# A layer's gate products woven among its value and query projections, and the second norm's sums placed later

### What does this kernel compute?

```python
def attn_shortconv_mixer(h, w_in, q_g, k_g, conv_w, w_out, tables):
    proj = h @ w_in  # (B,S,2304): q 512 | k 128 | v 128 | gate_b 512 | gate_c 512 | conv_in 512
    q, k, v, gate_b, gate_c, conv_in = jnp.split(proj, splits, axis=-1)
    q = apply_axial_rope(rmsnorm(q.reshape(B, S, N_Q_HEADS, HEAD_DIM), q_g), tables)
    k = apply_axial_rope(rmsnorm(k.reshape(B, S, N_KV_HEADS, HEAD_DIM), k_g), tables)
    attn_out = gqa_block_attention(q, k, v)                    # (B,S,512)
    conv_out = gate_b * dwconv3(gate_c * conv_in, conv_w)       # (B,S,512)
    return jnp.concatenate([attn_out, conv_out], axis=-1) @ w_out

# in reference(), for each layer
        h = rmsnorm(x, g[0])
        mix = ...                       # the mixer above in even layers
        x = x + rmsnorm(mix, g[1])
        y = conv_ffn(rmsnorm(x, g[2]), ffn_w_up[i], ffn_conv_w[i], ffn_w_down[i])
        x = x + rmsnorm(y, g[3])
```

### What does the change do?

In every chunk c, the gate product of tile t-1 now stands right after the `z` products of tile t, and the query of tile t after that; in the version before, all four gate products of a chunk stood behind its last `z` (and query). The weights of the gate (`cg`) are now asked for ahead of the chunk's query weights. `s2` of tile 0 moves from behind `o` (1,6) to behind `o` (2,2), and `s2` of tile 1 from ahead of `o` (2,7) to behind it. Nothing is computed that was not computed before.

In layer 2 the lead already does `z` (0,0), `z` (0,1) and the four queries of tile 1. Its fill list began `z` (0,2), `z` (0,3), `gb` (0,0); it now begins `gb` (0,0), `z` (0,2), `gb` (0,1). In layer 0 it begins `z` (0,0), `q` (1,0), `z` (0,1), `gb` (0,0).

```diff
 def fill_items(li):
-    out = [("z", 0, 0), ("q", 1, 0), ("z", 0, 1), ("q", 1, 1), ("z", 0, 2), ("q", 1, 2), ("z", 0, 3), ("q", 1, 3)]
-    out = [it for it in out if it not in LEAD_ITEMS[li]] + [("gb", 0, t) for t in range(4)]
-    out += [("z", 1, t) for t in range(4)] + [("gb", 1, t) for t in range(4)]
-    for c in (2, 3):
+    out = []
+    for c in range(4):
         for t in range(4):
-            out += [("z", c, t), ("q", c, t)]
-        out += [("gb", c, t) for t in range(4)]
+            out.append(("z", c, t))
+            if t:
+                out.append(("gb", c, t - 1))
+            if c != 1:
+                out.append(("q", c or 1, t))
+        out.append(("gb", c, 3))
+    out = [it for it in out if it not in LEAD_ITEMS[li]]
     out += [("o", 0, d) for d in range(8)] + [("o", 1, 0), ("s1", 0)] + [("o", 1, d) for d in range(1, 7)]
-    out += [("s2", 0), ("o", 1, 7), ("o", 2, 0), ("s1", 1)] + [("o", 2, d) for d in range(1, 7)]
-    out += [("s2", 1), ("o", 2, 7)]
+    out += [("o", 1, 7), ("o", 2, 0), ("s1", 1), ("o", 2, 1), ("o", 2, 2), ("s2", 0)]
+    out += [("o", 2, d) for d in range(3, 8)] + [("s2", 1)]
     return out
...
             for c in range(4):
                 out.append((("cz", li, c), "w_in", e, 6144 + 2048 * c, 2048))
+                out.append((("cg", li, c), "w_in", e, 14336 + 1024 * c, 1024))
                 if c > 1:
                     out += [(("q01", li, c), "w_in", e, 2048, 2048), (("q23", li, c), "w_in", e, 4096, 2048)]
-                out.append((("cg", li, c), "w_in", e, 14336 + 1024 * c, 1024))
```

### What does the profiler show before the change?

How to read it: one execution, slowest core, us unless ns; L and a number is a source line. 1 busy time by engine, 2 the same in 40 slices (tenths; PEclk the granted TensorE clock), 3 DMA queues, 4 the chain that set the end, 5 groups by cost and what they waited for, 6 DMA issues and landing times.

```text
span 3032.7 us, 44060 instructions; the slowest of 8 cores (3019.4 to 3032.7 us)
## 1 busy us (share of the span) xinstructions
PE 2849.6 (94%) x18520; PEld 1602.7 (53%) x18520; DVE 1909.9 (63%) x2431; ACT 1694.1 (56%) x2209; POOL 1320.7 (44%) x1184
## 2 busy tenths in 40 slices
PE   4999988999999999999978999899999999999998
PEld 1333323666665665666633333256666666566665
DVE  4556655838678584847554565767484867858283
ACT  3677775536555555545446777745455655554343
POOL 4302364617455362525252124575362744635152
PEclk8999999999999999999999999999999999999999
DMA  6211323667566564666612022247574655657685
GB/s 164 44 18 32 63 35 63 107 110 114 96 100 111 87 113 80 109 112 105 114 40 49 11 53 49 42 77 123 98 121 84 113 92 100 109 95 143 108 147 104
DMA packets 74742, 268.12 MB, mean 88 GB/s; under 512 B 7984, under 2 KB 9136, under 8 KB 74544
## 3 DMA queue, kind: packets, MB, share of 16 engines
q0 software_dynamic: 61632, 241.20, 47.6%
q1 hardware_dynamic: 12912, 24.10, 2.6%
HBM read 498.05 MB, written 8.39 MB: 167 GB/s over the span
## 4 chain that ended last, share of the span: by engine, by line
PE 69%; DVE 18%; ACT 6%; POOL 3%; DMA 2%; issue 2%; SPq 0%; DVEq 0%; ACTq 0%; POOLq 0%
PE ps L253 69%; DVE tmp L267 8%; DVE hT L267 3%; DVE at L267 2%; ACT tmp L258 1%; ACT pt L259 1%; DMA xT<-xT 1%; DMA w<-w_up 1%; POOL xT L263 1%; POOL at L263 1%; ACT L259 1%; ACT ps L259 1%; DVE ev L267 1%; ACT ps L258 1%; DVE hf L279 1%
## 5 line engine op out<-in xcount | busy, mean ns | idle before, releaser
L253 PE MATMUL ps<-hT,w 128*128 128x344 bf16 (+3 forms) x9536 | 1537.0, 319 | 40.3 <-DVE tmp L267 10.5
L253 PEld LDWEIGHTS ps<-hT,w 128*128 128x128 bf16 x9536 | 916.3, 98 | 627.6 <-issue 54.9
L267 DVE SCALAR_TENSOR_TENSOR tmp<-ps,prm,tmp 128x682 f32<-128x682 f32 (+4 forms) x1056 | 968.4, 927 | 372.7 <-ACT tmp L258 352.7
L258 ACT ACTIVATE tmp<-ps,prm 128x682 f32<-128x682 f32 (+4 forms) x528 | 436.8, 830 | 603.9 <-PE ps L253 598.5
L253 PE MATMUL ps<-act,w 128*128 128x340 bf16 (+7 forms) x4048 | 624.3, 310 | 19.2 <-DVE act L267 14.9
L259 ACT ACTIVATE pt<-ps,cst 128x1024 bf16<-128x1024 f32 x512 | 539.5, 1112 | 167.7 <-PE ps L253 167.6
L253 PEld LDWEIGHTS ps<-act,w 128*128 128x128 bf16 x4048 | 395.6, 98 | 223.4 <-DVE act L267 16.9
L263 POOL TENSOR_TENSOR act<-tmp,tmp 128x682 bf16<-128x682 f32 (+4 forms) x252 | 413.5, 1641 | 171.0 <-ACT tmp L258 169.5
L299 POOL DMA_DIRECT2D w<-w_up x264 | 152.4, 577 | 438.8 <-PE ps L253 397.2
L258 ACT ACTIVATE sqa<-ps 128x340 bf16<-128x340 f32 (+5 forms) x176 | 80.1, 455 | 355.0 <-PE ps L253 354.9
L258 ACT ACTIVATE tmp<-tmp 128x682 f32<-128x682 f32 (+4 forms) x264 | 201.9, 765 | 27.6 <-DVE tmp L267 27.3
(11 more groups left out here) (122 smaller groups left out, 2327.3 us busy)
## 6 DMA issues: line engine op xcount, KB each, us to landing
w<-w_up POOLq DMA_DIRECT2D x264, 512.0 KB, 5.7
w<-w_dn POOLq DMA_DIRECT2D x92, 704.0 KB, 7.2
w<-w_out POOLq DMA_DIRECT2D x32, 512.0 KB, 5.3
w<-w_in POOLq DMA_DIRECT2D x22, 512.0 KB, 6.6
xT<-xT SPq DMA_DIRECT2D x3, 2048.0 KB, 10.1
cos<-cosT SPq DMA_DIRECT2D x13, 256.0 KB, 3.3
wp<-w_pool POOLq DMA_DIRECT2D x6, 512.0 KB, 6.0
wlate<-w_dn POOLq DMA_DIRECT2D x4, 704.0 KB, 13.9
```

Of the source, the lines that this page charges most:

```text
L253: return self.ride(self.e.matmul(out, lhsT, rhs, start=start, stop=stop), last)
L258: return self.ride(self.e.activation(out=out, in_=in_, func=func, scale=scale), last)
L267: return self.ride(self.e.scalar_tensor_tensor(out=out, in0=in0, scalar=scalar, in1=in1, op0=op0, op1=op1), last)
```

### How fast was the old version?

| what | value |
|---|---|
| time, median of 3 runs | 3033.02 us (3032.07 to 3347.43) |
| profiled execution, its own time | 3034.28 us |
| its span (slowest core) | 3032.7 us |
| PE busy over the span | 2849.6 us (94%) |
| DVE, ACT, POOL busy | 1909.9, 1694.1, 1320.7 us |
| chain of work that ended last | PE 69%, DVE 18%, ACT 6%, POOL 3%, DMA 2%, issue 2% |
| PE waited for POOL hT, whole span | 24.8 us in 9 waits, longest 8.3 us |
| PE waited for anything, 230 to 360 us (layer 0's loop) | 1.1 us |
| PE waited for anything, 1740 to 1870 us (layer 2's loop) | 1.3 us |
| granted clock, 360 to 420 us and 1860 to 1920 us | 0.97 and 0.97 |
| granted clock, 420 to 480 us and 1920 to 1980 us | 1.00 and 1.00 |

### What did the forecast say?

The prediction took TensorE to bound both attention loops. Its terms were 12 us gained less 5 less 1.5, about 5 us faster: 3028 us, range 3015 to 3040.

### Did it help?

New time over old: 1.0032, so close to no change.

The changed kernel took 3043.44 us (median of 8 executions, 3041.01 to 3380.88) against 3035.6 us (median of 8, 3032.07 to 3347.43) for the kernel before. The ratio is 1.0032, 95% interval 1.002 to 1.0044: slower by about 10 us. (The longest executions are ones in which a whole die ran at a lower clock; the ratios here leave them out.)

A forecast was written before the change was run, and what follows sets the result against it.

The forecast's parts named there:

- TensorE's waits for GpSimd's squares fall away, about 12 us: Second norm's sums, layers 0 and 2: waits of 8.9 us together go, plus clock dips of about 1.5 us a layer.
- The first gate product of layer 2 waits 4 to 5.5 us for its weights: Start of layer 2's loop: first fill becomes a gate product with weights asked for late; counted as 5 us lost.
- The query weights of chunk 3 add 0 to 2 us a layer: Both loops: these weights are asked for only after chunk 2's last gate product; counted as 1.5 us lost in all.
- the 6.5 forecast: Losses from the new order of gate products and weights: 5 us for gate weights in layer 2, 1.5 us for query weights.
- VectorE has room: Both attention loops: weaving the gate products only spreads VectorE's work, which has room; no time was counted for it.
- The strongest way to the other side: Later sums push 16 multiplications into output-bank emptying, layer 2's late start halves the clock: about 20 us lost, 3041 us; no separate chance.

### Why was the prediction wrong?

The forecast was 3028 us, about 5 us faster; the kernel became about 10 us slower (ratio 1.0032, 1.002 to 1.0044).

**The main cause.** The later sums push VectorE's eight multiplications for tile 0's second norm into a stretch where GpSimd runs eight (layer 0) or nine (layer 2) adds and squares without a gap. One multiplication, usually 0.74 us, then takes 9.3 us in layer 0 and 10.3 us in layer 2. Behind it VectorE's copies out of PSUM come late, and TensorE stands for 5.4 to 6.6 us in layer 0 and 11.4 us in layer 2, after which the granted clock is 0.91 and 0.89 over the 60 us around it. With these multiplications put 12 loop steps later in the changed kernel and nothing else altered, the kernel took 3021.8 us instead of 3041.0 (profiled executions), and the two loops together 22.6 us less (381.1 for 388.6, 361.7 for 376.8; medians of the cores).

**"TensorE's waits for GpSimd's squares fall away, about 12 us": right in kind, somewhat small.** None of these waits is left in the two loops. With the later sums alone and the multiplications moved out of the way, the loops were 8.9 and 6.3 us shorter than before, 15 us together.

**"The first gate product of layer 2 waits 4 to 5.5 us for its weights": right in kind, too large.** The wait was 2.6 to 4.5 us on the eight cores, and with the new order of gate products and weights alone that loop took 3.0 us more.

**"The query weights of chunk 3 add 0 to 2 us a layer": right in kind, not settled in size.** On some cores TensorE waited 1.0 to 3.5 us for weights in a loop's middle, on others not at all. With the new order of gate products and weights alone layer 0's loop took 2.7 us more; beside the later sums the same order made it 0.5 us longer. Over both loops the new order cost 5.7 us by itself, 4.0 us beside the later sums, and 2.9 us with the multiplications put later as well, against the 6.5 forecast. These are differences between single profiles of all eight cores.

**"VectorE has room", and so no term for the multiplications that move along with the sums: the step that failed.** The room was read from an average, and for the woven gate products it held: with their new order alone, TensorE's new waits for VectorE in the loops are of 1.2 us at most, except for three of 2.3 to 3.3 us on two of the cores, two of them at the place where other cores waited for weights. But the multiplications that follow the sums moved too, and the forecast's sum put their delay at nothing. Before, they ran from 406.8 to 414.6 us in layer 0, when GpSimd had ended its squares at 400.8 us; the longest took 1.5 us. After, they start while GpSimd is in its next run. The sum lacked 8.4 us in layer 0 (a loop of 388.1 us with the later sums alone, of 379.7 with the multiplications also put later) and 13.1 us in layer 2 (373.3 and 360.2). With it the terms come to -15.2 (the waits gone) + 21.5 = +6.3 us, and with the 2.9 to 5.7 us of the new order of gate products and weights to 9.2 to 12.0 us, against 10.3 us measured on the two loops and about 10 us on the whole kernel.

The trace of the kernel before already had such a held instruction. It is `qT<-num,den`, which multiplies the attention's result by the reciprocal of its denominators. In layer 2, VectorE and then GpSimd:

```profile
1895.46 2.57 DVE L287 RECIPROCAL den<-den 128x128 f32<-128x128 f32 x3
1898.06 6.55 DVE L267 SCALAR_TENSOR_TENSOR qT<-num,den 128x512 bf16<-128x512 f32 x1
```

```profile
1896.59 1.05 POOL L263 TENSOR_TENSOR sq<-evh 128x512 bf16<-128x512 f32 x1
...
1901.03 2.03 POOL L263 TENSOR_TENSOR hT<-xT 128x512 bf16<-128x512 f32 x2
1903.03 1.03 POOL L263 TENSOR_TENSOR sq<-evh 128x512 bf16<-128x512 f32 x1
```

The instruction takes 0.69 us when nothing is in its way; here it ends at 1904.61, 0.55 us after GpSimd's gapless run. It is 6.54 to 6.57 us on all eight cores, and there is a second one of 4.2 us some 51 us later. TensorE waited for nothing behind them, so they show in none of its waits; a list of VectorE's longest instructions against their median would have pointed to the missing term.

**The strongest way to the other side** was named as those multiplications delaying the emptying of output banks, with 3041 us. The place was right and the reason was not: it is not their number but their being slowed and held by GpSimd that makes the delay, as they cost TensorE no long wait 12 steps later, amid bank copies too. That its losses of about 20 us came near the 21.5 measured is luck, since no held instruction was priced in it.

The Trainium skill's page "SBUF — State Buffer", section "Who interferes with whom", says that a VectorE instruction with two SBUF inputs contends with a GpSimd instruction that reads SBUF. Its section "SBUF: two separate sides" adds that the one which starts first has the shared ports for the whole instruction and the other fully blocks. The trace agrees in kind: the held instruction reads `xT` and `sinq`, both in SBUF, while the copies out of PSUM in the same stretch take their usual 0.68 us. The page speaks of a block of one whole instruction; by the GpSimd rows, of 1.0 to 1.3 us, that would have made a multiplication some 1 us longer, which fits those of 1.4 to 1.8 us. For the held one the measured 9.3 us decides otherwise.

### What carries over to other kernels?

When an item is moved on the limiting engine, follow what it triggers on the others, and look at what each engine will be doing at the new time, not at its busy share. In this kernel an elementwise instruction of VectorE that reads two SBUF operands should not stand ahead of a copy that TensorE waits for while GpSimd has a long gapless run. Putting it behind the run took both long waits away; spreading GpSimd's work over more steps, which only shortened its runs, cut the wait in layer 2 from 11.4 to 6.1 us. Such a collision shows in a trace as a single instruction of many times its median duration, counted as busy and not as idle, and it can be seen before a change, while it still costs nothing. Moving the instructions in question alone is the cheapest test, and here it turned the loss of 10 us on the two loops into a gain of 12.

### What was not expected of the hardware?

A VectorE multiplication was held for a whole run of GpSimd instructions, not for one: 9.3 us against a gapless run of 8.7 us, 10.3 against 9.7, and, with GpSimd's work for tile 1 spread over more steps, 6.1 against 5.5 and 3.9 against 3.3. In each of these cases it got through only at the end of the run. It is not only this instruction: `qT<-num,den`, 0.69 us when nothing is in its way, was held for 6.5 and 4.2 us in the kernel before, for 4.3 us with the multiplications put later, and for 5.3 us with GpSimd's work spread.

What decides between a hold and a short delay stays open. Right before the held multiplication others did get in between GpSimd's instructions, at 1.4 to 1.8 us each, and GpSimd's own then took 1.5 and 1.7 us; during a hold GpSimd's take their usual 1.0 and 1.3 us. A weight load issued by GpSimd just ahead (0.6 us) isn't what it takes: it stood 0.5 us ahead of the held multiplications, but 2.1 to 10.5 us ahead of the held `qT<-num,den`.

The operands as the reason (two in SBUF) weren't tried by themselves. The traces speak for it, as within the same runs copies out of PSUM took 0.68 us and reciprocals with one SBUF operand about 0.9 us, as elsewhere.

In layer 2 a wait of 11.4 us of TensorE cost 13.1 us of the loop; the granted clock around it was 0.89, against 1.00 in the kernel before.
